# A transpose that broadcasts row-sum inverses, with 64 columns of weights instead of 128

## The edit

The transpose takes the column broadcast to 64 columns, not 128, so that it writes 64 PSUM partitions. ScalarE's copy reads partitions 0 to 63 and writes the half of the rows that GpSimd reads for that head: 0 to 63 for even heads, 64 to 127 for odd ones. Counts of instructions and waits are as before.

```diff
     def sums_place(m):
         j = m % TT
-        return rinvTp[:] if j == 8 else rinvT[:, (j // 2) % 2, (j % 2) * P:(j % 2) * P + P]
+        rows = slice(VDIM * (m // TT % 2), VDIM * (m // TT % 2) + VDIM)
+        return rinvTp[rows, :] if j == 8 else rinvT[rows, (j // 2) % 2, (j % 2) * P:(j % 2) * P + P]
...
-                    ins = a.activation(sums_place(m), PS[:, b, CH:CH + P], ACT.Copy)
+                    ins = a.activation(sums_place(m), PS[0:VDIM, b, CH:CH + P], ACT.Copy)
...
-                    ins = nc.tensor.transpose(PS[:, b, CH:CH + P], sum_inv[:, m % 2:m % 2 + 1].broadcast_to([P, P]), ident[:])
+                    ins = nc.tensor.transpose(PS[0:VDIM, b, CH:CH + P], sum_inv[:, m % 2:m % 2 + 1].broadcast_to([P, VDIM]), ident[:])
```

## What the kernel has to compute

```python
s = einsum('bqhd,bkhd->bhqk', qblk, k) * scale
p = softmax(s, axis=-1)
o = einsum('bhqk,bkhd->bqhd', p, v)          # V_DIM = 64
yc = (o * silu(c_z)) @ w_br_c
```

## Where the time went without the edit

| | |
|---|---|
| time, median of 3 runs (range) | 2198.72 us (2196.66 to 2199.6) |
| profiled execution, span | 2195.9 us |
| busy PE / weight loads / VectorE / ScalarE / GpSimd | 97% / 93% / 48% / 40% / 34% |
| the chain that ended last | PE 87%, VectorE 5%, issue 3%, ScalarE 3% |
| mean granted TensorE clock | 0.994 |
| attention of the two layers, first and last copy of the inverse sums | 308 us and 1683 us |

### One profiled run, no edit

The page is one execution under the profiler, slowest core; times in us unless marked ns, Lnnn a source line. Parts: engine busy times, 40 slices in busy tenths (PEclk is TensorE's granted clock), DMA queues, the critical chain, the costliest instruction groups (busy, mean ns, idle before and its releaser), DMA issues.

```text
span 2195.9 us, 36267 instructions
## 1 busy us (share of the span) xinstructions
PE 2120.0 (97%) x13185; PEld 2036.2 (93%) x13185; DVE 1045.3 (48%) x2639; ACT 887.2 (40%) x2223; POOL 752.5 (34%) x728
## 2 busy tenths in 40 slices
PE   6999999999999999999999999999999999999997
PEld 4899979888899999999989998888888999999997
DVE  3441268777855667663162313877875011120313
ACT  2521268888831212113152214888886121121312
POOL 1323134544422243333441322444543123433252
PEclk9999999999999999999999999999999999999999
DMA  9711000000343333224255100000014111111132
GB/s 285 260 36 31 26 1 2 1 1 2 125 155 96 94 86 91 81 72 143 70 194 164 31 11 26 1 2 1 2 57 163 37 49 37 51 44 42 55 125 86
DMA packets 194623, 155.69 MB, mean 71 GB/s; under 512 B 8636, under 2 KB 186000, under 8 KB 193424
## 3 DMA queue, kind: packets, MB, share of 16 engines
q1 hardware_dynamic: 194448, 153.38, 22.7%
HBM read 124.89 MB, written 28.48 MB: 70 GB/s over the span
## 4 chain that ended last, share of the span: by engine, by line
PE 87%; DVE 5%; issue 3%; ACT 3%; DMA 1%; POOL 0%; SPq 0%; DVEq 0%; ACTq 0%; POOLq 0%
PE ps L1649 23%; PE ps L1651 23%; PE ps L1650 23%; PE ps L1841 5%; PE ps L1866 3%; PE ps L1867 3%; DVE probsT L1507 1%; DVE partmax L1494 1%; PE ps L1659 1%; DMA raw<-in_w_mod 1%; PE ps L1884 1%; PE ps L1845 1%; ACT mixed_out L903 1%; DVE mod_sums L1306 1%; DVE xn_high L1276 0%
## 5 line engine op out<-in xcount | busy, mean ns | idle before, releaser
L1649 PE MATMUL ps<-xn_high,split_br 128*128 128x384 f32 x1584 | 531.7, 336 | 0.0
L1651 PE MATMUL ps<-xn_high,split_br 128*128 128x384 f32 x1584 | 529.3, 334 | 0.0
L1650 PE MATMUL ps<-xn_low,split_br 128*128 128x384 f32 x1584 | 529.2, 334 | 0.0
L1001 ACT ACTIVATE sigmoids<-ps 128x384 f32<-128x384 f32 x144 | 70.5, 493 | 612.1 <-PE ps L1651 612.1
L1043 POOL TENSOR_TENSOR split_br<-raw,split_br 128x1024 fp32r<-128x1024 f32 x82 | 198.0, 2415 | 320.5 <-ACT split_br L729 320.5
L1650 PEld LDWEIGHTS ps<-xn_low,split_br 128*128 128x128 f32 x1584 | 297.5, 188 | 0.0
L1649 PEld LDWEIGHTS ps<-xn_high,split_br 128*128 128x128 f32 x1584 | 297.4, 188 | 0.0
L1651 PEld LDWEIGHTS ps<-xn_high,split_br 128*128 128x128 f32 x1584 | 297.3, 188 | 0.0
L1507 DVE TENSOR_TENSOR probsT<-ps,probsT 128x384 fp32r<-128x384 f32 x384 | 213.3, 556 | 86.5 <-ACT probsT L884 52.2
L868 ACT ACTIVATE probs<-ps,negmax 128x384 f32<-128x384 f32 (+1 forms) x400 | 229.4, 574 | 5.3 <-DVE negmax L1500 5.3
L884 ACT ACTIVATE probsT<-ps 128x384 fp32r<-128x384 f32 x384 | 188.6, 491 | 81.9 <-PE ps L1841 54.4
(11 more groups left out here) (228 smaller groups left out, 4150.2 us busy)
## 6 DMA issues: line engine op xcount, KB each, us to landing
raw<-in_w_in SPq DMA_DIRECT2D x74, 512.0 KB, 4.0
raw<-in_w_mod SPq DMA_DIRECT2D x48, 512.0 KB, 5.3
park_high<-xn_high SPq DMA_DIRECT2D x6, 1536.0 KB, 6.1
park_low<-xn_low SPq DMA_DIRECT2D x6, 1536.0 KB, 10.6
xn_high<-park_high SPq DMA_DIRECT2D x2, 4608.0 KB, 16.1
rows<-in_x_sample SPq DMA_DIRECT2D x16, 512.0 KB, 6.7
raw<-in_w_out SPq DMA_DIRECT2D x16, 512.0 KB, 6.6
rows_mid<-rows SPq DMA_DIRECT2D x9, 512.0 KB, 2.6
```

The source lines that it names most:

```text
L1649: mm(out, wh, xh, start=first, stop=False)
L1650: mm(out, wh, xl, start=False, stop=False)
L1651: return mm(out, wl, xh, start=False, stop=last)
```

## Measured

The edit hardly moved the run time (+0.19%).

The changed kernel takes 2201.97 us (median of 21 runs, 2200.58 to 2206.47), against 2197.78 us for the kernel before in as many runs beside it: ratio 1.0019, 95% interval 1.0014 to 1.0025. It is slower by 4.2 us, small but clear of the noise.

A forecast was written before the change was run, and what follows sets the result against it. The prediction took TensorE to set the pace in the attention, busy for 97% of the span. Its terms, 144 x 0 us on TensorE and 144 x 0 us on ScalarE, gave 2198.5 us, range 2195.5 to 2202 us.

The forecast's parts named there:

- the one way to a slower kernel: TensorE drains because wide weights after the narrow transpose can't load ahead: 0.16 us, 144 times, 23 us; slower 0.08.
- the term for ScalarE: ScalarE's copy of the inverse sums: 64 partitions take as long as 128, so 144 x 0 us.
- TensorE's term: Transpose of the inverse sums: the streamed identity sets the duration, not the width of the weights; 144 x 0 us.

## Looking back

### Why the prediction was wrong

The prediction was no change, 2198.5 us; the kernel became slower by 4.2 us (2201.97 against 2197.78 us, ratio 1.0019 with an interval of 1.0014 to 1.0025). That the measured time still lies 0.03 us inside the stated range of 2195.5 to 2202 us is luck: no term of the sum makes the kernel slower, and the one way to a slower kernel that it named gave 2222 us.

**The main cause.** In the odd heads ScalarE's copy of the inverse sums now writes rows 64 to 127, and so it no longer overlaps its neighbours on ScalarE, which start at partition 0. Before, it started 104 ns ahead of its predecessor's end, and the next activation 115 ns ahead of its own end; after the change it waits until 12 ns after the one, and the next until 25 ns after the other (medians). In the distance of starts, from its predecessor to the copy and from the copy to the next, that is 503 + 294 ns instead of 388 + 157 ns: 252 ns for each of the 62 copies that an exponential follows, some 16 us of ScalarE. With the change made in the even heads alone, whose copy starts at partition 0, the kernel took 2197.60 us beside 2197.96 us of the kernel before. With a start at partition 64 on one side in every head it took 2206.22 us beside 2198.46 us: loss gone, loss doubled.

**The step that failed.** The prediction sized the copy by its duration: ScalarE's other copies of 64 partitions (L903) take at least 270 ns for 128 elements, against 272 ns for the old copy, so the term for ScalarE was put at 144 x 0 us. The duration was nearly right, the new copy takes 256 to 271 ns. But what this copy takes of ScalarE is the distance of starts, 252 ns more in the odd heads, and the prediction had read that distance for TensorE alone. The L903 copies, which it cited, all move rows between the halves (it said some), and they showed the cost in the same trace before:

```profile
347.21 0.59 ACT L921 ACTIVATE key_value<-ps 64x512 f32<-64x512 f32 x1 [0.24 <-PE ps L1651]
...
347.83 0.38 ACT L903 ACTIVATE mixed_out<-ps 64x256 f32<-64x256 f32 x1
...
348.24 0.49 ACT L884 ACTIVATE probsT<-ps 128x384 fp32r<-128x384 f32 x1
```

The copy that moves rows between the halves starts 24 ns after its predecessor's end, and the next activation 24 ns after its own; none of the 80 copies of this line in that trace overlaps a neighbour. Neighbours that both start at partition 0 overlap, as L884 and the copy of the sums did in every tile before. The Trainium skill, in "ScalarE: Activation LUTs", section "What ACT_TABLE_LOAD costs", gives the overlap of back-to-back activations as about 93 ns; the traces here show 104 and 115 ns for this copy where the start partitions agree, and no overlap where they differ, and the measurement decides.

**How it reached the end of the kernel.** The prediction argued that VectorE, which waits for the copy, starts no earlier; it did not ask whether it starts later. VectorE's last subtraction of a tile waited longer for this copy, and TensorE waited longer for what VectorE does from there on. In us in total, times and the longest, before:

```profile
DVE probsT L1507 <- ACT sum_inv_rows L891: 29.5, 85, 0.7
...
PE ps L1866 <- DVE mixed_out L1528: 15.4, 26, 0.7
...
PE ps L1841 <- DVE probsT L1507: 10.9, 29, 0.5
...
PE ps L1841 <- DVE q_value L1470: 2.9, 14, 0.2
```

and after:

```profile
DVE probsT L1508 <- ACT sum_inv_rows L892: 35.2, 86, 0.9
...
PE ps L1867 <- DVE mixed_out L1529: 16.5, 26, 0.8
...
PE ps L1842 <- DVE probsT L1508: 12.2, 33, 0.6
...
PE ps L1842 <- DVE q_value L1471: 3.4, 14, 0.3
```

The subtraction frees the PSUM bank for the transposes of the next tile, and the work that VectorE does behind it, the scaled queries of the next head (L1470) and the mixed output (L1528), frees other banks and comes later too. In heads 1, 3 and 5 TensorE lost 0.11 us on every second tile, about 0.44 us a head: of the four steps of such a head in layer 0 one came with the subtraction, two with the queries and one with the mixed output. In the tiles between, the lag did not grow. Head 7 lost 1.05 us. There the delay also ran on along ScalarE: in its first tile, in layer 0, the exponential behind the copy of the sums, the next copy of transposed probabilities, VectorE's subtraction and TensorE's next transposes all came 5.38 to 5.40 us later than before, where the head had begun 5.15 us later. Why the other odd heads were spared this second step was not tested. So of the 16 us of ScalarE 4.3 us came out at the end: 1.99 us in one layer and 2.29 us in the other.

**What held.** TensorE's term was right. The prediction held that the moving operand, the identity with its 128 columns as before, sets the time of the transpose; with 64 columns of weights instead of 128 it stayed at 272 ns, and its distance from the start of the transpose ahead at 0.11 us. The weight load fell from a median of 137 to 110 ns, and no gain from it shows: with the wide transpose put back, the two attentions lost 2.09 and 2.28 us, against 1.99 and 2.29 us with the narrow one.

**The rival that did not come.** The prediction's way to a slower kernel was a drain of TensorE when wide weights follow narrow ones, 23 us. It is excluded: the matmuls behind the narrow transpose start as before (0.28 us to the second one in both traces), and with the wide transpose put back and the copy left as changed the loss stayed, 2202.64 us beside 2198.46 us. The Trainium skill, in "TensorEngine Tiling (Array Packing)", section "Key Properties", says that a change of tiling mode drains TensorE; no run here shows a drain behind a transpose with 64 columns.

### What to carry to other kernels

To price an instruction on a busy engine, read the distance from start to start, for it and for the ones beside it, and not its duration. Before a ScalarE instruction is cut to the upper half of the partitions, look in the trace whether instructions that begin there still overlap those that begin at partition 0; here, in the odd heads, the full 128 partitions were cheaper than the upper 64 that were needed. A change of zero on the engine that bounds the kernel is not yet zero: ask also who waits for the other engines' part, and whether it comes later.

### What the runs showed of the hardware

Neighbouring activations overlapped here only where both the partition that is read first and the one that is written first were those of the neighbour. All of 0 to 64, 64 to 64 and 64 to 0 were tried next to 0 to 0: each began 11 to 13 ns after its predecessor's end, and the following exponential 24 to 27 ns after its own. Two copies of the same kind in a row did overlap: the copy of the sums from 0 to 64 with the copy of the mixed output from 0 to 64 behind it by 96 ns, and both from 64 to 0 by 99 ns; but the copy from 64 to 64 and then that from 0 to 64 did not, 25 ns. The number of partitions did not matter: 64 that begin at 0 overlapped with 128 that begin at 0, by about 100 ns on either side. No starts other than 0 and 64 were tried. Why the engine does this the traces don't show.
